# Strassen's seven products in the two feed-forward blocks of a hybrid encoder step

## The chip, the core and the metric

One core of a Trainium2 chip runs the whole step as one launch. The metric is the device time of a launch in microseconds (us). The core has TensorE (PE in the profile, its weight loads PEld), VectorE (DVE), ScalarE (ACT), GpSimd (POOL), and SyncE (SP), which here only starts transfers.

## What is computed

The reference is one layer of an encoder on 592 tokens (64 sample tokens, 16 meta tokens, 512 prompt tokens), with D_MODEL 1024 and D_FF 2816:

```python
def swiglu(x, w_in, w_out):
    a, b = jnp.split(x @ w_in, 2, axis=-1)
    return (jax.nn.silu(a) * b) @ w_out

h = h + 0.5 * swiglu(rmsnorm(h, norm_ffn1), ffn1_w_in, ffn1_w_out)
proj = rmsnorm(h, norm_mix) @ w_in          # then state space branch and attention branch
h = h + (sigmoid(g_ssm) * (o_ssm @ w_br_ssm) + sigmoid(g_attn) * (o_attn @ w_br_attn)) @ w_out
h = h + 0.5 * swiglu(rmsnorm(h, norm_ffn2), ffn2_w_in, ffn2_w_out)
y = rmsnorm(h, norm_final)
```

Only the two swiglu blocks concern us. The first handles 592 tokens, the second 576 (the meta tokens have no output).

## The kernel before, in words

Activations lie transposed: features on the 128 partitions, tokens along the free axis. A linear layer is a series of matmuls with a 128x128 weight tile stationary and one half of the tokens (296, in the second block 288) moving. For fp32 accuracy every operand is split into an upper part of type fp32r and the rest: weights `wh` and `wl`, activations `xah`/`xal` or `xbh`/`xbl`. Each block product is then three matmuls, wh·xh, wh·xl and wl·xh.

The unit of work is a duo: 256 weight columns, loaded by SP into one of two slots of `raw` (L604 and below). ScalarE rounds a slot into `wh` (L919), VectorE subtracts to get `wl` (L1324), and PE runs `unit` twice (L1718), once for each 128 output features. A duo into the hidden layer takes 128 columns of the a side and 128 of the b side: 2 units x 8 contraction tiles x 3 x 2 token halves = 96 matmuls. VectorE then multiplies both by the row scale `rs` (L1374, L1376), ScalarE applies Silu (L974), VectorE multiplies (L1378), and the hidden tile is split again (L976, L1330). The hidden layer's 22 tiles go in parts of 8, 8 and 6 (`THIRDS`): after each part four duos of w_out (6 matmuls for each tile and unit) add it into `h` (L1365). PSUM has 8 banks; duos take banks 0 to 3 and 4 to 7 in turn. Each engine runs its own list in order and waits on semaphores. Ahead of the first block the input is transposed while its first duo runs; the sums of squares for the norm are gathered by ScalarE (L939) and VectorE (L1347), summed over partitions by PE, and their root's reciprocal is `rs` (L1356).

GpSimd does nothing in either block; between them it computes quarters of `wl` (L808) and parts of the state space branch (L827, L849).

## Time and profile before

| | |
|---|---|
| time, median of 3 runs | 2026.74 us (2025.75 to 2026.93) |
| the profiled execution's own span | 2024.6 us |
| PE busy | 1975.7 us, 98% of the span, 14807 matmuls |
| VectorE, ScalarE, GpSimd busy | 927.0, 804.5, 428.6 us |
| moved by DMA | 190.06 MB, 94 GB/s on average |
| the two feed-forward blocks | about 16 to 459 us, and 1585 to 2004 us |

The page gives busy time by engine, the span in 40 slices, DMA queues, the chain of work that ended last, and groups of instructions by code line: how many, their union of busy time, the mean of one, and the engine's idle time ahead of them with what ended it. A matmul's own duration says little, since matmuls overlap; their number in a window gives the pace.

### The profile page before, as it was taken

How to read it: one execution, taken by the hardware profiler on the slowest of the kernel's cores; microseconds unless marked ns; L12 is line 12 of the kernel's file. 1: busy time of each engine (PE TensorE's matmuls, PEld its weight loads, DVE VectorE, ACT ScalarE, POOL GpSimd, SP SyncE). 2: the span in 40 equal slices, each digit the busy share in tenths (PEclk: the TensorE clock that was granted, in tenths of full speed). 3: DMA queues.
4: the chain of work that ended last, by engine and by line, in shares of the span. 5: the costliest groups of instructions: out<-in, count | busy, mean ns of one | idle time of the engine just before them, and what ended most of it. 6: DMA issues, size and time to landing. Idle time of an engine off the chain costs nothing. (4 is left out here: it accounts for less than half of the span.)

```text
span 2024.6 us, 36908 instructions
## 1 busy us (share of the span) xinstructions
PE 1975.7 (98%) x14807; PEld 1926.7 (95%) x14807; DVE 927.0 (46%) x1547; ACT 804.5 (40%) x1537; POOL 428.6 (21%) x516
## 2 busy tenths in 40 slices
PE   6999999997999999999999999999999999999997
PEld 6999999997899999999999999999999999999997
DVE  4433432457763466346635661214454543343343
ACT  5221221235565566546655664333223321221223
POOL 1000000005644264426432643232100000000000
PEclk9999999999999999999999999999999999999998
DMA  5222222213325222612161324315433223222222
GB/s 156 67 86 76 83 83 84 73 56 112 94 87 175 67 77 65 188 54 81 60 208 34 92 70 149 104 60 170 129 105 107 75 83 95 69 83 93 74 68 63
DMA packets 226659, 190.06 MB, mean 94 GB/s; under 512 B 10880, under 2 KB 214976, under 8 KB 225376
## 3 DMA queue, kind: packets, MB, share of 16 engines
q1 hardware_dynamic: 221568, 173.76, 28.6%
q0 software_dynamic: 4416, 14.32, 2.3%
q8 instruction: 89, 1.46, 0.3%
q14 instruction: 42, 0.34, 0.1%
q10 hardware_dynamic: 544, 0.17, 0.0%
HBM read 168.89 MB, written 19.33 MB: 93 GB/s over the span
## 5 line engine op out<-in xcount | busy, mean ns | idle before, releaser
L1718 PE MATMUL ps<-xah,wh 128*128 128x296 f32 (+1 forms) x2336 | 516.0, 302 | 7.0 <-DVE xal L1336 3.6
L1718 PE MATMUL ps<-xah,wl 128*128 128x296 f32 (+1 forms) x2336 | 514.5, 302 | 0.0
L1718 PE MATMUL ps<-xal,wh 128*128 128x296 f32 (+1 forms) x2336 | 509.3, 299 | 0.0
L1718 PEld LDWEIGHTS ps<-xah,wh 128*128 128x128 f32 x2336 | 377.3, 189 | 8.8 <-DVE xal L1336 3.8
L1718 PEld LDWEIGHTS ps<-xal,wh 128*128 128x128 f32 x2336 | 379.1, 189 | 0.0
L1718 PEld LDWEIGHTS ps<-xah,wl 128*128 128x128 f32 x2336 | 376.8, 189 | 0.1
L808 POOL TENSOR_TENSOR wl<-raw,wh 128x512 fp32r<-128x512 f32 (+1 forms) x184 | 232.5, 1271 | 406.6 <-ACT wh L927 406.3
L1718 PE MATMUL ps<-xbl,wh 128*128 128x288 f32 (+1 forms) x1312 | 282.6, 297 | 0.0
L1718 PE MATMUL ps<-xbh,wh 128*128 128x288 f32 (+1 forms) x1312 | 281.1, 295 | 1.0 <-DVE xbl L1330 1.0
L1718 PE MATMUL ps<-xbh,wl 128*128 128x288 f32 (+1 forms) x1312 | 280.7, 295 | 0.0
L919 ACT ACTIVATE wh<-raw 128x2048 fp32r<-128x2048 f32 x84 | 160.1, 1906 | 242.1 <-PE ps L1718 242.1
L1324 DVE TENSOR_TENSOR wl<-raw,wh 128x2048 fp32r<-128x2048 f32 x85 | 194.9, 2293 | 104.2 <-ACT wh L919 91.4
L1718 PEld LDWEIGHTS ps<-xbh,wl 128*128 128x128 f32 x1312 | 212.8, 190 | 0.0
L1718 PEld LDWEIGHTS ps<-xbh,wh 128*128 128x128 f32 x1312 | 210.6, 188 | 1.2 <-issue 1.2
L1718 PEld LDWEIGHTS ps<-xbl,wh 128*128 128x128 f32 x1312 | 209.7, 188 | 0.0
L1376 DVE TENSOR_TENSOR full<-ps,rs 128x592 f32<-128x592 f32 (+1 forms) x44 | 33.7, 766 | 225.3 <-PE ps L1718 225.2
L1730 PE MATMUL ps<-wh,xal 128*128 128x256 f32 (+1 forms) x440 | 128.0, 291 | 0.0
L1730 PE MATMUL ps<-wh,xah 128*128 128x256 f32 (+1 forms) x440 | 125.7, 286 | 1.2 <-ACT zr L1111 1.2
L1730 PE MATMUL ps<-wl,xah 128*128 128x256 f32 (+1 forms) x440 | 124.9, 284 | 0.0
L1365 DVE SCALAR_TENSOR_TENSOR h<-ps,h 128x592 f32 (+3 forms) x56 | 42.8, 764 | 160.2 <-PE ps L1718 160.0
L927 ACT ACTIVATE wh<-raw 128x512 fp32r<-128x512 f32 (+1 forms) x192 | 110.3, 591 | 0.2
L1549 DVE SCALAR_TENSOR_TENSOR cvt<-xp,parh,cvt 128x595 f32<-128x595 f32 x96 | 98.5, 1026 | 18.9 <-ACT cvt L1176 17.0
(280 smaller groups left out, 2427.9 us busy)
## 6 DMA issues: line engine op xcount, KB each, us to landing
raw<-in_ffn_w_in_dram SPq DMA_DIRECT2D x88, 512.0 KB, 4.9
raw<-in_w_in_dram SPq DMA_DIRECT2D x80, 512.0 KB, 4.7
raw<-in_ffn_w_out_dram SPq DMA_DIRECT2D x32, 512.0 KB, 4.0
brow<-acs_rows SPq DMA_DIRECT2D x8, 1184.0 KB, 6.9
raw<-in_w_br_ssm_dram SPq DMA_DIRECT2D x16, 512.0 KB, 4.0
raw<-in_ffn_w_out_dram SPq DMA_DIRECT2D x16, 384.0 KB, 3.5
bias<-bias_rows SPq DMA_DIRECT2D x32, 160.0 KB, 5.0
os_spill<-yT SPq DMA_DIRECT2D x8, 592.0 KB, 3.0
```

The source lines that it names most:

```text
L808: ins = pool.tensor_tensor(wl[:, slot, k, 0:cols], raw[:, slot, k, 0:cols], wh[:, slot, k, 0:cols].bitcast(F32), ALU.subtract)
L919: act.activation(wh[:, slot, :, 0:cols], raw[:, slot, :, 0:cols], ACT.Copy).then_inc(hi_ready, 1)
L927: act.activation(wh[:, slot, k, 0:cols], raw[:, slot, k, 0:cols], ACT.Copy).then_inc(hi_ready if c == 3 else hi_part, 1)
L1324: dve.tensor_tensor(wl[:, slot, :, 0:cols], raw[:, slot, :, 0:cols], wh[:, slot, :, 0:cols].bitcast(F32), ALU.subtract)\
L1365: dve.scalar_tensor_tensor(out=hm, in0=halves(b, half=half), scalar=0.5, in1=hm, op0=ALU.mult, op1=ALU.add)\
L1376: link(dve.tensor_tensor(in_halves(G["full"][:, n, :]), halves(4 * n + 2, half=half), rs, ALU.mult))
L1549: ins = dve.scalar_tensor_tensor(out=c, in0=xp[:, j, tap:tap + CO], scalar=parh[:, bass.ds(conv_tile(i, g, j) + 32 * tap, 1)], in1=c, op0= ...
L1718: ins = pe.matmul(bank(b + a, half), w[:, slot, k, j * P:(j + 1) * P], x[:, k, a * half:(a + 1) * half], start=(k == 0 and w is wh and x i ...
L1730: ins = pe.matmul(bank(b, 256, m), x[:, k, t * P:t * P + m], w[:, slot, k, :], start=(k == 0 and w is wh and x is xh), stop=(k == KT - 1 a ...
```

## The change

One level of Strassen's scheme (in Winograd's form) replaces the plain 2x2 block product in the duos marked fast. A fast duo is seen as weights in 2x2 blocks (two output tiles by two halves of the contraction) times activations in 2x2 blocks (two halves of the contraction by two halves of the tokens). Seven products (`PRODUCTS`) take the place of eight; each is 4 contraction tiles x 3 matmuls (into the hidden layer) or 3 x 3 (out of it). The parts of the hidden layer are 6, 6, 6 and 4; the last part's out duos and the very first duo stay plain. In a part of 6, hidden tiles 3, 4 and 5 ("late") also yield the block sums of the hidden activations with tiles 0, 1 and 2. Per feed-forward block: 21 fast and 1 plain duo in, 12 fast and 4 plain duos out.

Weights now fill 14 places of 512 columns, 7 in `wh` and 7 in `wl`, so each place is single: product p of the next duo can be prepared only after product p of the present one. GpSimd makes four weight sums per fast duo, two products with `rs`, and the sums of hidden activations (one, or three in a late duo); in out duos it adds into `h`. ScalarE copies four partial sums out of PSUM (`snap`) and rounds the weights in six instructions; VectorE computes the lower parts in six. The loops are unrolled. The core of the diff:

```diff
-THIRDS = [(0, 8), (8, 8), (16, 6)]
+PARTS = [(0, 6), (6, 6), (12, 6), (18, 4)]
+PLAIN = len(PARTS) - 1
+HALF_IN, HALF_OUT = 4, 3
+FAST, FAST_OUTS = 33, 12
...
+PRODUCTS = ((0, "B11", 3, True, 1), (1, "T1", 1, True, 2), (2, "T2", 3, False, 2), (3, "B22", 1, False, 3),
+            (4, "B21", 0, True, 4), (5, "T3", 3, False, 5), (6, "T4", 2, True, None))
+BATCHES = ((0, 1), (1, 2), (3, 1), (4, 1), (5, 1), (6, 1))
...
+                def sum_for(duo, p):
+                    hk, slot = duo.half_k, slots[duo.s]
+                    if duo.q > 1:
+                        pool.wait_ge(prod_done, 7 * (duo.d - 1) + p + 1)
+                    elif p > 3 or e:
+                        pool.wait_ge(lin_out, before_ffn[e] + 2 * (p > 3))
+                    if p == 1:
+                        pool.wait_ge(raw_ready[slot], 32 * (USES[e][slot] + duo.q // 2 + 1))
+                    a, b, op = {1: (quarter(slot, 2, 1, hk), quarter(slot, 2, 2, hk), ALU.add),
+                                2: (place(1, hk), quarter(slot, 1, 1, hk), ALU.subtract),
+                                3: (quarter(slot, 1, 2, hk), place(2, hk), ALU.subtract),
+                                5: (quarter(slot, 1, 1, hk), quarter(slot, 2, 1, hk), ALU.subtract)}[p]
+                    ins = pool.tensor_tensor(place(p, hk), a, b, op)
...
+                def first_difference(duo):
+                    j = duo.n
+                    pool.wait_ge(hid_made, 2 * duo.i + 2)
+                    pool.tensor_tensor(halfway(hlf[:, j, :], 2, half), halfway(full[:, duo.s, :], 2, half),
+                                       halfway(full[:, duo.s, :], 1, half), ALU.subtract).then_inc(t_made, 1)
...
+                for duo in duos:
+                    q, n, j = duo.q, duo.s, duo.n
+                    if q:
+                        first_sums(q + 1)
+                    if q == 1:
+                        first_difference(duos[0])
+                    if not duo.into:
+                        if duo.fast:
+                            m0, m1 = 2 * duo.n, 2 * duo.n + 1
+                            pool.wait_ge(snap_ready, 4 * duo.d + 3)
+                            pool.tensor_tensor(G["h"][:, m0, :], G["h"][:, m0, :], act[:, n, :], ALU.add).then_inc(h_added, 1)
+                            for t in (2, 1):
+                                if t == 1:
+                                    pool.wait_ge(snap_ready, 4 * duo.d + 4)
+                                h1 = halfway(G["h"][:, m1, :], t, half)
+                                pool.tensor_tensor(h1, h1, halfway(full[:, n, :], t, half), ALU.add).then_inc(h_added, 1)
+                            last_sum(q + 1)
+                        continue
+                    if duo.fast:
+                        pool.wait_ge(gated, duo.i + 1)
+                        for t in (2, 1):
+                            a = halfway(act[:, n, :], t, half)
+                            pool.tensor_tensor(a, a, halfway(G["rs"][:, :], t, half), ALU.mult).then_inc(scaled_ready, 1)
+                    if q and not duo.late:
+                        last_sum(q + 1)
+                    if duo.part == PLAIN or q == 0:
+                        continue
+                    if not duo.late:
+                        first_difference(duo)
+                        continue
+                    k = j - HALF_OUT
+                    stash = halfway(hlf[:, k, :], 2, half)
+                    pool.wait_ge(hid_made, 2 * duo.i + 1)
+                    pool.wait_ge(hid_ready, duos[q - HALF_OUT].hid + 2)
+                    pool.tensor_tensor(stash, halfway(full[:, n, :], 2, half), stash, ALU.subtract).then_inc(t_made, 1)
+                    last_sum(q + 1)
+                    pool.tensor_tensor(htlf[k][:, 2, :], halfway(full[:, n, :], 2, half),
+                                       halfway(hhf[:, k, :], 2, half), ALU.subtract).then_inc(t_made, 1)
+                    pool.wait_ge(hid_made, 2 * duo.i + 2)
+                    pool.wait_ge(hid_ready, duo.hid + 2)
+                    pool.tensor_tensor(stash, halfway(full[:, n, :], 1, half), stash, ALU.subtract).then_inc(t_made, 1)
...
+                def upper(duo, c):
+                    p, n = BATCHES[c]
+                    hk, slot = duo.half_k, slots[duo.s]
...
+                    if c == 0:
+                        act.wait_ge(raw_ready[slot], split_uses(slot))
+                    src = raw_place(slot, p, hk)
+                    if src is None:
+                        act.wait_ge(sums_ready, 3 * duo.d + {1: 1, 3: 2, 5: 3}[p])
+                        src = places(wlf, p, n, hk)
+                    act.activation(places(wh, p, n, hk), src, ACT.Copy).then_inc(hi_ready if c == 5 else wh_part, 1)
...
+                def snap(duo, which):
+                    prev = duos[duo.q - 2] if duo.q > 1 else None
+                    n = duo.s
+                    act.wait_ge(prod_done, 7 * duo.d + (1, 2, 3, 6)[which])
...
+                    dst = (halfway(actb[:, n, :], 1, half), halfway(full[:, n, :], 2, half),
+                           halfway(actb[:, n, :], 2, half), halfway(full[:, n, :], 1, half))[which]
+                    if which == 3 and duo.into:
+                        act.wait_ge(alpha_read, duo.f + 1)
+                    src = bank(duo.b + (1 if which == 1 else 3), half)
+                    act.activation(dst, src, ACT.Copy, scale=1.0 if duo.into else 0.5).then_inc(snap_ready, 1)
...
+                for duo in duos[1:]:
+                    q, prev = duo.q, duos[duo.q - 1]
+                    if duo.fast:
+                        snap(duo, 0)
...
+                        else:
+                            if prev.into:
+                                hidden_upper(prev, 1)
+                            next_upper(q, 4)
+                            next_upper(q + 1, 0)
+                            snap(duo, 1)
+                            if prev.into:
+                                hidden_upper(prev, 2)
+                            snap(duo, 2)
+                        after = duos[q + 1]
+                        if after.fast:
+                            next_upper(q + 1, *((3,) if q == 1 else (1, 2, 3)))
+                        else:
+                            split(slots[after.s], (prod_done, 7 * duo.d + 2), nk=4, to=after.s)
+                        if duo.into:
+                            silu(duo)
+                        snap(duo, 3)
+                        if duo.into:
+                            hidden_upper(duo, 0)
+                        next_upper(q + 1, 5)
+                        continue
...
+                def lower(duo, c):
+                    p, n = BATCHES[c]
+                    hk, slot = duo.half_k, slots[duo.s]
...
+                    src = raw_place(slot, p, hk)
+                    if src is None:
+                        src = places(wlf, p, n, hk)
+                    dve.tensor_tensor(places(wl, p, n, hk), src, places(wh, p, n, hk).bitcast(F32), ALU.subtract)\
+                        .then_inc(split_done if c == 5 else wl_part, 1)
...
+                def gate_a(duo):
+                    a = in_halves(actb[:, duo.s, :])
+                    if duo.fast:
+                        dve.wait_ge(snap_ready, 4 * duo.d + 3)
+                        dve.wait_ge(prod_done, 7 * duo.d + 5)
+                        link(dve.tensor_tensor(a, halves(duo.b, half=half), a, ALU.add))
+                        dve.tensor_tensor(a, a, rs, ALU.mult).then_inc(a_ready, 1)
...
+                def gate_b(duo):
+                    n = duo.s
+                    for t in (2, 1):
+                        b = halfway(full[:, n, :], t, half)
+                        if duo.fast:
+                            dve.wait_ge(snap_ready, 4 * duo.d + (2 if t == 2 else 4))
+                            dve.wait_ge(prod_done, 7 * duo.d + (6 if t == 2 else 7))
+                            ins = dve.tensor_tensor(b, b, bank(duo.b + (3 if t == 2 else 2), half), ALU.add)
+                            if t == 1:
+                                ins.then_inc(c_done, 1)
+                                dve.wait_ge(c_done, duo.i + 1)
+                            else:
+                                ins.then_inc(alpha_read, 1)
+                                dve.wait_ge(alpha_read, duo.f + 1)
+                            dve.wait_ge(scaled_ready, 2 * duo.f + 3 - t)
+                        elif t == 2:
+                            dve.wait_ge(gated, duo.i + 1)
+                        dve.tensor_tensor(b, b, halfway(actb[:, n, :], t, half), ALU.mult).then_inc(hid_made, 1)
...
+                def add_pair(duo, u):
+                    dve.wait_ge(prod_done, 7 * duo.d + (5, 7)[u])
+                    dve.wait_ge(h_added, 3 * duo.o + (1, 3)[u])
+                    hm = in_halves(G["h"][:, 2 * duo.n + u, :])
+                    dve.scalar_tensor_tensor(out=hm, in0=halves(duo.b + 2 * u, half=half), scalar=0.5, in1=hm, op0=ALU.mult, op1=ALU.add)\
+                        .then_inc(dve_free, 1)
+                    st.dve.up()
...
+                for duo in duos[1:]:
+                    q, prev = duo.q, duos[duo.q - 1]
+                    if duo.fast:
+                        if prev.into:
+                            hidden_lower(prev, 2)
+                        next_lower(q + 1, 0)
+                        if duo.into:
+                            gate_a(duo)
+                            if duos[q + 1].fast:
+                                next_lower(q + 1, 1, 2)
+                            else:
+                                split(slots[duos[q + 1].s], nk=4, to=duos[q + 1].s)
+                            gate_b(duo)
+                            hidden_lower(duo, 0)
+                            next_lower(q + 1, 3)
+                            hidden_lower(duo, 1)
+                        else:
+                            next_lower(q + 1, 1, 2)
+                            add_pair(duo, 0)
+                            next_lower(q + 1, 3)
+                            add_pair(duo, 1)
+                        next_lower(q + 1, 4, 5)
                         continue
...
+                def fast(duo, extra=None):
...
+                    first = not duo.into and duo.n == 0
+                    for p, name, b, start, ready in PRODUCTS:
+                        if ready is None:
+                            duo_split()
+                        else:
+                            pe.wait_ge(wl_part, 5 * duo.d + ready)
+                        if p in (2, 3, 5):
+                            pe.wait_ge(snap_ready, 4 * duo.d + {2: 1, 3: 2, 5: 3}[p])
+                        if duo.q == 1 and name in ("T1", "T4"):
+                            pe.wait_ge(xt_ready, 5 * e + (4 if name == "T1" else 5))
+                        if first:
+                            before_last, end = duos[duo.q - HALF_OUT - 1], duos[duo.q - 1]
+                            pe.wait_ge(hid_ready, {"B11": before_last.hid + 2, "T1": before_last.hid + 2, "B22": end.hid + 1,
+                                                   "T2": end.hid + 2, "B21": end.hid + 3, "T3": end.hid + 4, "T4": end.hid + 5}[name])
+                        for k in range(duo.half_k):
+                            for w, low in ((wh, 0), (wh, 1), (wl, 0)):
+                                ins = pe.matmul(bank(duo.b + b, half), weights_of(w, p, k), operand(duo, name, k, low),
+                                                start=(start and k == 0 and w is wh and low == 0), stop=(k == duo.half_k - 1 and w is wl), skip_group_check=not start)
+                        ins.then_inc(prod_done, 1)
...
```

## Rows read from the trace of the kernel before

**Rows 1.** The page: busy by engine, GpSimd and TensorE clock in 40 slices.
```profile
PE 1975.7 (98%) x14807; PEld 1926.7 (95%) x14807; DVE 927.0 (46%) x1547; ACT 804.5 (40%) x1537; POOL 428.6 (21%) x516
...
POOL 1000000005644264426432643232100000000000
PEclk9999999999999999999999999999999999999998
```
**Rows 2.** Windows inside each block: stretch, length, busy (instructions) by engine, clock, DMA.
```profile
100.00:400.00 300.00, 300.00 (x2198) 300.00 (x2197) 110.21 (x98) 63.25 (x53) 0.00 (x0) 1.00 0.27 80
1700.00:1900.00 200.00, 200.00 (x1512) 200.00 (x1512) 72.40 (x64) 41.43 (x33) 0.00 (x0) 1.00 0.29 84
```
**Rows 3.** PE's waits, longest first: line, waited for, us, times, longest.
```profile
PE ps L1797 <- POOL scanm L776: 12.2, 1, 12.2
PE ps L1797 <- DVE tstack L1518: 7.3, 1, 7.3
PE ps L1718 <- DVE xal L1336: 3.6, 4, 1.4
```
**Rows 4.** VectorE groups by shape: count, busy us, mean ns, idle before.
```profile
L1324 DVE TENSOR_TENSOR wl<-raw,wh 128x2048 fp32r<-128x2048 f32 x85 | 194.9, 2293 | 104.2 <-ACT wh L919 91.4 <-ACT wh L1042 12.4
...
L1376 DVE TENSOR_TENSOR full<-ps,rs 128x592 f32<-128x592 f32 x22 | 17.0, 774 | 116.2 <-PE ps L1718 116.2
```
**Rows 5.** ScalarE groups by shape, same columns.
```profile
L919 ACT ACTIVATE wh<-raw 128x2048 fp32r<-128x2048 f32 x84 | 160.1, 1906 | 242.1 <-PE ps L1718 242.1
L927 ACT ACTIVATE wh<-raw 128x512 fp32r<-128x512 f32 x160 | 98.1, 629 | 0.2
L974 ACT ACTIVATE act<-act 128x592 f32<-128x592 f32 x22 | 15.4, 700 | 72.6 <-DVE act L1374 72.6
L1132 ACT ACTIVATE gates<-ps 128x296 f32<-128x296 f32 x16 | 6.8, 422 | 0.0
```
**Rows 6.** GpSimd by source line: duration ns min/median/max.
```profile
L808 POOL TENSOR_TENSOR wl<-raw,wh x184: 725/1285/1850, 471.8 to 1376.6; 128x512 fp32r<-128x512 f32 x152, 128x256 fp32r<-128x256 f32 x32
```
**Rows 7.** The page's DMA issues: KB each, us from issue to landing.
```profile
raw<-in_ffn_w_in_dram SPq DMA_DIRECT2D x88, 512.0 KB, 4.9
```
**Rows 8.** Timeline around 574 and 622 us: start, us, engine, instruction.
```profile
573.37 0.83 DVE L1549 SCALAR_TENSOR_TENSOR cvt<-xp,parh,cvt 128x595 f32<-128x595 f32 x1
573.50 1.85 POOL L808 TENSOR_TENSOR wl<-raw,wh 128x512 fp32r<-128x512 f32 x1 [7.35 <-ACT wh L927]
574.24 1.75 DVE L1549 SCALAR_TENSOR_TENSOR cvt<-xp,parh,cvt 128x595 f32<-128x595 f32 x1
...
621.54 1.30 POOL L808 TENSOR_TENSOR wl<-raw,wh 128x512 fp32r<-128x512 f32 x1 [5.79 <-ACT wh L927]
622.01 1.37 DVE L1538 TENSOR_TENSOR wl<-raw,wh 128x512 fp32r<-128x512 f32 x1 [0.75 <-ACT wh L927]
```
**Rows 9.** VectorE by source line, between the blocks: duration ns min/median/max.
```profile
L1602 DVE TENSOR_TENSOR y<-ps,tokt x40: 412/424/426, 541.0 to 1211.1; 128x256 f32<-128x256 f32 x32, 80x256 f32<-80x256 f32 x8
...
L1607 DVE TENSOR_TENSOR y<-y x40: 422/426/1014, 541.7 to 1211.9; 128x256 f32<-128x256 f32 x32, 80x256 f32<-80x256 f32 x8
```
**Rows 10.** Timeline around 554 us, GpSimd and VectorE.
```profile
553.29 0.79 POOL L849 TENSOR_TENSOR xd<-xbt,tokt 128x256 f32<-128x256 f32 x1
553.84 2.02 DVE L1575 TENSOR_TENSOR mb<-eb,cbm 128x512 f32<-128x512 f32 x1
554.04 1.27 POOL L808 TENSOR_TENSOR wl<-raw,wh 128x512 fp32r<-128x512 f32 x1
```
**Rows 11.** Timeline of both blocks' openings, VectorE and PE.
```profile
31.31 0.54 PE L1718 MATMUL ps<-xah,wh 128*128 128x296 f32 x2 [1.05 <-DVE xal L1336]
34.57 6.05 DVE L1347 TENSOR_TENSOR ss<-ss,full 128x592 f32<-128x592 f32 x7
44.05 3.85 DVE L1356 RECIPROCAL rs<-rs 128x592 f32<-128x592 f32 x1 [0.32 <-ACT rs L944]
1586.82 0.81 DVE L1336 SCALAR_TENSOR_TENSOR xbl<-h,par,xbh 128x576 fp32r<-128x576 f32 x1
1602.65 3.75 DVE L1356 RECIPROCAL rs<-rs 128x576 f32<-128x576 f32 x1
```
**Rows 12.** Windows between the blocks, where PE stood twice; columns as in rows 2.
```profile
481.28:502.00 20.72, 13.76 (x102) 13.17 (x100) 17.36 (x18) 9.79 (x15) 13.58 (x14) 1.00 0.17 52
502.00:512.20 10.20, 6.87 (x24) 5.29 (x25) 8.96 (x19) 5.05 (x12) 2.50 (x2) 0.50 0.28 83
```

More of the change, by code:

```diff
@@ L90, in looped, with __init__, duos_of @@
         c.i, c.per, c.n = None, 0, b + p * iters
+class Duo:
+    def __init__(self, ffn, q, into, part, n, fast, before):
+        self.ffn, self.q, self.into, self.part, self.n, self.fast = ffn, q, into, part, n, fast
+        self.d, self.i, self.f, self.o, self.hid, self.made = before
+        self.half_k = HALF_IN if into else HALF_OUT
+        self.late = into and part != PLAIN and n >= HALF_OUT
+        self.b = 4 * (q % 2)
+        self.s = q % 2
+def duos_of(ffn):
+    d, i, f, o, hid, made, out = FAST * ffn, 22 * ffn, 21 * ffn, FAST_OUTS * ffn, (3 * 21 + 4) * ffn, 36 * ffn, []
+    for part, (_, nt) in enumerate(PARTS):
+        for into, count in ((True, nt), (False, 4)):
+            for n in range(count):
+                fast = len(out) > 0 if into else part != PLAIN
+                duo = Duo(ffn, len(out), into, part, n, fast, (d, i, f, o, hid, made))
+                out.append(duo)
+                d += fast
+                i += into
+                f += into and fast
+                o += fast and not into
+                if into:
+                    hid += 1 if part == PLAIN else 5 if duo.late else 2
+                    made += 0 if part == PLAIN else 3 if duo.late else 1
+    assert d == FAST * (ffn + 1) and f == 21 * (ffn + 1) and made == 36 * (ffn + 1) and hid == 67 * (ffn + 1)
+    return out
+FFN_DUOS = [duos_of(0), duos_of(1)]
+ADDED = 8 * len(PARTS)
+PRODUCTS = ((0, "B11", 3, True, 1), (1, "T1", 1, True, 2), (2, "T2", 3, False, 2), (3, "B22", 1, False, 3),
+            (4, "B21", 0, True, 4), (5, "T3", 3, False, 5), (6, "T4", 2, True, None))
+BATCHES = ((0, 1), (1, 2), (3, 1), (4, 1), (5, 1), (6, 1))
 class Stream:
@@ L336, in sem, with both @@
             return ctx.enter_context(nc.semaphore(name))
+        def both(name, shape, scope=ctx):
+            with ExitStack() as brief:
+                plain = sb(name + "_plain", shape, F32, brief)
+            return sb(name, shape, F32R, scope), plain
         h_spill = nc.dram_tensor("h_spill", [P, KT * TOK], F32).ap()
@@ L898, in _ @@
                     to += c1 - c0
+            for k in range(4):
+                input_sums(1, G2, k)
+            ffn(1, G2, (1, 0))
         @block.scalar
@@ L1825, in _ @@
             xr.up(KT)
[L1826 removed]
+            ffn(0, F1, (1, 1, 0), opening)
             xr.up(KT)
```

609 lines of the change are left out of this document (410 added, 199 removed).

## Prediction, made before the changed kernel was run

> **What bounds the kernel now.** I read the page first: PE is busy 98% of the span at nearly full clock, GpSimd is idle in both feed-forward blocks (the zeros at both ends of its digits) [rows 1]. The windows inside the blocks come next, since matmuls overlap and only their number gives a pace: 2198 in 300 us, 136.5 ns each with 296 columns, and 1512 in 200 us, 132.3 ns with 288; PE never idle, granted clock 1.00 [rows 2]. So the blocks (3168 matmuls each by the code) cost 432.4 and 419.1 us. PE's list of waits has two long entries outside the blocks and 3.6 us in the first opening [rows 3]. PE bounds the blocks; VectorE (37% of the window) and ScalarE (21%) have room.
>
> **What is removed.** A fast duo in has 84 matmuls for 96, a fast duo out 63 for 72: 11.5 us for 13.1, and 8.6 for 9.8. Per block 21 x 12 + 12 x 9 = 360 fewer, so 49.1 + 47.6 = 96.8 us if PE stays the bound.
>
> **What is added, by engine.** Alone, VectorE takes 2.29 us for 2048 columns and 0.774 for 592 [rows 4]: 1.04 ns a column and 0.16 fixed, hence 0.69 for 512, 1.23 for 1024, 0.47 for 296. A fast duo in has five lowerings of 512 and one of 1024 (4.69), gate_a 2 x 0.775, gate_b 4 x 0.47, and hidden lowerings of 296: two, in a late duo five; 9.0 and 10.4 us of 11.5. A fast duo out has 5.3 of 8.6. ScalarE, by its rows of 2048, 512, 592 and 296 columns [rows 5]: 5 x 0.63 + 1.05, four snaps of 0.42, Silu 0.70, two to five copies of 0.42: 7.4 to 8.7 us. GpSimd takes 1.285 us for 512 columns and 0.725 for 256 [rows 6], 2.19 ns a column, so 0.81 for 296, 1.46 for 592: four sums, two products with rs and one (late: three) sums of activations, 7.6 or 9.2 us. Each by itself fits. SP's loads land in 4.9 us [rows 7]; a slot is free about 5 us earlier than GpSimd's first sum of the next but one duo needs it, so they cost nothing unless VectorE falls behind, and then VectorE is the bound anyway.
>
> **The turn between VectorE and GpSimd.** They don't run side by side. Where GpSimd's subtraction at 573.50 met a VectorE instruction with two SBUF inputs that ended at 574.20, it ended at 575.35, 1.15 us after it; the next VectorE instruction began at 574.24 and ended at 575.99, 0.64 us after GpSimd. At 621.54 GpSimd had 1.30 us, and VectorE's 512-column subtraction ended 0.54 us after it: 1.37 us for the 0.69 it takes alone [rows 8]. One waits while the other streams; only the fixed parts overlap. A VectorE instruction with one input from PSUM isn't touched: 412 to 426 ns in 40 cases beside the same GpSimd work, while the same shape with both inputs in SBUF goes from 422 to 1014 [rows 9]. So a GpSimd instruction holds the turn for its duration less 0.14 (1.15 for 512 columns, 0.67 for 296, 0.86 for 384, 1.32 for 592), a VectorE one with two SBUF inputs for 1.04 ns a column (0.53, 0.31, 0.62 for 512, 296, 592).
>
> The Trainium skill ("SBUF — State Buffer", Who interferes with whom) states this: a VectorE instruction with two SBUF inputs contends with a GpSimd one that reads SBUF, and whoever starts first holds the shared ports for the whole instruction. It speaks against the change, and these traces agree. On order a row differs: VectorE began to wait at 553.84 and still let GpSimd's next instruction, begun at 554.04, go first, 2.02 us for its 0.69 [rows 10]; by the page alone one waiting would cost at most one hold.
>
> So the holds per duo, in the first block:
> - in, not late: GpSimd 4 x 1.15 + 3 x 0.67 = 6.6; VectorE 3.73 (weights) + 0.62 + 2 x 0.31 + 2 x 0.31 = 5.6; together 12.2
> - in, late: 7.95 + 6.5 = 14.5
> - in, last part: 5.9 + 5.6 = 11.5
> - out: 6.1 + 2.8 = 8.9
>
> PE needs 11.5 and 8.6. So the turn, not PE, bounds the fast duos. It can't be taken all the time either: GpSimd waits for Silu while VectorE does gate_a's first step from PSUM (0.7), and gate_b and the hidden tiles go to and fro between VectorE, GpSimd and ScalarE. Laying out one duo's queues in order with these durations, from gate_a to the next gate_a, I get 13.2 (not late), 15.5 (late), 12.9 (last part; there ScalarE's first snap of the next duo stands behind its wait for the hidden tile, and PE's third product waits for that snap), and 8.9 out. These I take. The bounds: the holds alone below; above, VectorE's whole time plus all GpSimd's holds less what VectorE reads from PSUM: 13.9, 16.7, 13.1, 9.9.
>
> First block: a part of 6 is 3 x 13.2 + 3 x 15.5 + 4 x 8.9 = 121.7; three of them with one plain first duo, 365; last part 4 x 12.9 + 4 x 6.55 (plain, 48 matmuls) = 77.8. Total 442.8 against 432.4: +10.4. Second block: holds for weights don't shrink with the tokens, so 13.1, 15.35, 12.8, 8.8 (and 12.7, 6.35 plain): 437.9 against 419.1, +18.8.
>
> **Openings.** In the first block PE runs without a gap from 31.31; VectorE ends the sums of squares at 40.6 and the reciprocal at 47.9 [rows 11], ahead of PE's need at 51. Now ahead of those sums VectorE also has one lowering (0.7), four of 888 columns (4.3) and one pair (1.9), with three GpSimd holds between (3.5), less the split that it had (2.3): they end at about 49. PE, which asks for them after the second product of duo 1 (41), stands some 8 us, and duo 2 waits again for the reciprocal and duo 0's gate. Such a stand may also cost clock: between the blocks PE was busy 13.8 of 20.7 us, with 7.3 us waited at one place [rows 3], and then ran 10.2 us at a granted 0.50, the lower of its levels, 1.2 GHz [rows 12]; ten us of matmuls at half pace are 5 us, which I weigh at half. I take +11 (5 to 18). In the second block VectorE ends its last activation tile at 1587.6 [rows 11] as before, but ScalarE's first snap of duo 1 stands behind the root and duo 0's Silu, and the latter behind the 3.75 us reciprocal; PE's third product waits for it: +5 (0 to 8). The unrolled loops I cost at nothing: the part between the blocks is unrolled already, and PE's waits there show none for code. At worst a few us. The gaps of 1 to 4 us a duo that I expect inside the blocks are left without a charge on the clock, as is the 3.6 us of waits in the first opening, where it stayed at 1.00.
>
> **Sum.** +10.4 + 18.8 + 16 = +45 on 2024.6, a span of 2069.8; the runs' median lies 2.1 above the span, so 2072 us.
>
> **The rivals.**
> 1. *The turn packs well* (the holds alone, 12.2/14.5/11.5/8.9). First block 420.2, second 415.3, together -16; with the openings 0: 2027, no change. For it: queues hold several instructions, and late duos could borrow from out duos. Against it: every weight place is single, and gate_a can't begin before PE's fifth product. Chance 0.17, spread over 2005 to 2045.
> 2. *Faster: the two engines miss each other.* If GpSimd's instructions fall where VectorE waits for PE, PE stays the bound, and only the openings are lost: -97 + 16 = -81, 1946 us. It decides where the holds of a late duo are under some 10.8 us, PE's 11.5 less the gate's 0.7; by rows they are 14.5. GpSimd's part would have to be 4.3 for 7.95. Chance 0.11, spread 1940 to 2005.
> 3. *VectorE's waits don't overlap with anything* (13.9/16.7/13.1/9.9), GpSimd going twice in a row as in [rows 10]: +39.6 and +47, with openings +103, 2130 us. If the gaps also halve PE's clock now and then, it ends there too. Chance 0.14, from 2098 up.
> 4. *The scheme doesn't save what it says*: matmuls as many, or slower, since each weight tile is now used once and not for two token halves in turn. Against it: the trace counts a load for every matmul already (14807 each) [rows 1]. Were the pace 10% worse, a duo in would take 12.6 and one out 9.5, still about the turn, so this hides behind the forecast. Chance 0.03, same time or above.
>
> **How the numbers follow.** The forecast has 0.55, 2045 to 2098. Faster by over 0.2% (4 us, about what a measurement of this kernel can tell from no change) takes rival 2 and nearly half of rival 1: 0.19. Within 0.2%: 0.05, from rival 1. Slower: 0.76. The range runs from 2008, which leaves out rival 2 and a little of rival 1, to 2112, which leaves out half of rival 3.
>
> **What would show it.** GpSimd's 512-column sums at 1.29 us alone but 1.6 to 1.9 in the mean; VectorE's 512-column lowerings well over 0.69 in the mean, its instructions from PSUM unchanged; VectorE's busy share in the blocks over 90%, PE's near 85%; PE waiting for VectorE's lowerings and ScalarE's snaps; PE's matmuls 720 fewer at the same pace where it runs; a late duo 2 us longer than an early one; out duos at PE's 8.6 to 9. I am wrong if VectorE's lowerings keep 0.69 beside GpSimd (rival 2), or if out duos and early duos run at PE's pace and only late ones don't (rival 1).

## The result, and the profile after

The changed kernel takes 2122.3 us (median of 4 runs, 2120.4 to 2123.6), 1.047 times the kernel before (95% interval 1.0457 to 1.0486). Slower was forecast, at 2072 us with a range of 2008 to 2112; the time is 50 us above the forecast and 10 above the range.

The page after, busy time, share of the span and number of instructions by engine, then the span in 40 slices (beside [rows 1]):

```profile
span 2121.3 us, 37219 instructions
...
PE 1930.2 (91%) x14087; PEld 1856.7 (88%) x14087; DVE 1393.8 (66%) x2151; ACT 1066.9 (50%) x2271; POOL 1071.1 (50%) x1024
...
PE   5788798889899999999999999999999789888787
...
DVE  5898989877765356346635661224555898989874
...
POOL 5578686852464345425432642232112578687760
```

The 720 matmuls are gone (14807 before), yet PE's digits fall from 9 to 7 and 8 in both blocks. Six-tile parts, 180 to 300 us, beside [rows 2] (columns as there):

```profile
180.00:300.00 120.00, 102.90 (x714) 99.26 (x714) 106.75 (x120) 61.28 (x125) 90.92 (x73) 0.97 0.24 71
```

714 matmuls in 120 us are 168 ns each where it was 136.5; PE is busy 86%, VectorE 89%, GpSimd 76%. PE's waits, beside [rows 3] (line, waited for, us in total, times, longest):

```profile
PE ps L2256 <- ACT full L1258: 37.9, 32, 1.4
PE ps L2256 <- DVE wl L1756: 35.7, 41, 5.5
PE ps L2256 <- ACT act L1258: 28.9, 24, 3.8
PE ps L2256 <- DVE htl L1803: 14.1, 3, 4.7
PE ps L2256 <- DVE hk L1803: 13.9, 3, 4.6
```

L1258 is ScalarE's snap, L1756 VectorE's weight lowering, and L1803 its lowering of a hidden tile, six times nearly 5 us: one for each six-tile part. Groups of VectorE and GpSimd in 80 to 430 us (count, busy us, mean ns, idle before), beside [rows 4, 6, 9]:

```profile
L1756 DVE TENSOR_TENSOR wl<-wl_plain,wh 128x512 fp32r<-128x512 f32 x32 | 45.0, 1408 | 2.5 <-ACT wh L1232 2.5
L1756 DVE TENSOR_TENSOR wl<-raw,wh 128x512 fp32r<-128x512 f32 x48 | 43.5, 923 | 0.0
...
L1795 DVE TENSOR_TENSOR full<-full,act 128x296 f32<-128x296 f32 x32 | 25.6, 799 | 2.3 <-POOL act L952 1.3
...
L1785 DVE TENSOR_TENSOR full<-full,ps 128x296 f32<-128x296 f32 x32 | 14.4, 451 | 0.0
```

```profile
L904 POOL TENSOR_TENSOR wl_plain<-raw 128x512 f32<-128x512 f32 x31 | 46.8, 1512 | 0.0
L952 POOL TENSOR_TENSOR act<-act,rs 128x296 f32<-128x296 f32 x32 | 35.1, 1116 | 41.4 <-ACT act L1262 41.4
```

Lowerings of 512 columns take 0.92 or 1.41 us for 0.69 alone; the 296-column product with both inputs in SBUF 0.80, the sum of the same shape with one in PSUM 0.45. GpSimd's sum takes 1.51 for 1.285.

**Where the time went.** All of it but 0.9 us ahead of the first matmul lies in the two blocks: the first takes 491.7 us for 443.0 (+48.7), the second +47.4, by the first and last matmul of each; the stages between are only shifted. Read duo by duo from the starts of PE's matmuls, in the first block:

| | forecast, us | measured, us |
|---|---|---|
| duo in, not late | 13.2 | 12.9 (first of a part), 13.3 |
| three late duos | 46.5 | 13.3 + 13.3 + 15.2 = 41.8 |
| first duo out of a part | 8.9 | 16.0 to 16.2 |
| the other duos out | 8.9 | 9.5 |
| a whole part of six | 121.7 | 126.0, 126.3 |
| last part | 77.8 | 80.8 |
| openings (first three duos of each block), over the periods above and over what the kernel before lost there | +11, +5 | +22.3, +11.6 |

In the first duo out PE stands 4.7 us ahead of the third product (5.0 from one matmul's start to the next), here in the timeline (start, duration, engine, line) and in two windows of the same duo:

```profile
137.81 1.16 DVE L1756 TENSOR_TENSOR wl<-raw,wh 128x384 fp32r<-128x384 f32 x1
138.89 0.46 DVE L1803 TENSOR_TENSOR htl<-hl_plain,hth 128x296 fp32r<-128x296 f32 x1
...
139.49 0.59 PE L2256 MATMUL ps<-hth,wh 128*128 128x296 f32 x1 [4.71 <-DVE htl L1803]
```

```profile
136.10:142.90 6.80, 3.41 (x14) 3.44 (x15) 6.80 (x9) 3.71 (x10) 5.34 (x6) 0.50 0.02 4
142.90:147.20 4.30, 4.30 (x33) 4.30 (x33) 3.32 (x4) 2.20 (x4) 3.77 (x4) 1.00 0.56 185
```

PE needs a sum of the last late tile that VectorE lowers at 138.89, with a weight lowering ahead of it. PE stands from 134.8 to 139.5. From 136.1 its granted clock is 0.50 (1.2 GHz) for 6.8 us, and the 14 matmuls in that stretch start 247 ns apart where the others start 136 ns apart: 1.6 us more.

The first opening, timeline of VectorE and of GpSimd (beside [rows 11]):

```profile
36.88 0.53 DVE L1727 SCALAR_TENSOR_TENSOR xtl_plain<-h,par,xtl_plain 128x296 f32<-128x296 f32 x1 [1.50 <-POOL xtl_plain L880]
...
37.89 0.68 DVE L1756 TENSOR_TENSOR wl<-raw,wh 128x512 fp32r<-128x512 f32 x1
38.49 7.94 DVE L1734 TENSOR_TENSOR xtl<-xtl_plain,xth 128x888 fp32r<-128x888 f32 x4
46.36 2.89 DVE L1756 TENSOR_TENSOR wl<-wl_plain,wh 128x1024 fp32r<-128x1024 f32 x2
49.17 6.92 DVE L1698 TENSOR_TENSOR ss<-ss,hh_plain 128x592 f32<-128x592 f32 x7
```

```profile
39.21 2.13 POOL L904 TENSOR_TENSOR wl_plain<-raw 128x512 f32<-128x512 f32 x1
41.41 2.01 POOL L904 TENSOR_TENSOR wl_plain<-wl_plain,raw 128x512 f32<-128x512 f32 x1
```

Four lowerings of 888 columns take 7.94 us against four GpSimd sums at 2.0 to 2.1 us: 1.98 us a pair, the streams of both one behind the other. The sums of squares end at 56.1 where the forecast had 49 and the kernel before 40.6. VectorE comes to the first weight lowering only at 37.89: ahead of it stand the sums of the input's block halves (L1727), the last ones waiting for GpSimd's (L880), 1.5 us in the row shown.

The granted clock of both openings, the second one's window behind the first's:

```profile
16.00:89.00 73.00, 50.86 (x300) 48.34 (x301) 54.26 (x62) 41.79 (x69) 30.98 (x24) 0.86 0.21 55
1634.00:1686.00 52.00, 42.09 (x278) 40.95 (x277) 43.90 (x49) 25.74 (x44) 26.27 (x21) 0.90 0.17 48
```

In the first it is 0.50 from 47.3 to 61.0 and from 71.2 to 78.0 us, with 50 matmuls at 247 ns: 5.5 us. In the second it is 0.50 for 10.2 us in two stretches, with 40 matmuls at 240 ns for 132: 4.3 us.

### The profile page after: what moved, and what is told of

Its sections match the earlier page's. It is cut to its first block and busy times, and to the rows that moved or that the text cites. A ratio compares the mean times of both kernels' runs of the same rounds, so it can differ in the third digit from the quotient of the medians.

```text
span 2121.3 us, 37219 instructions
## 1 busy us (share of the span) xinstructions
PE 1930.2 (91%) x14087; PEld 1856.7 (88%) x14087; DVE 1393.8 (66%) x2151; ACT 1066.9 (50%) x2271; POOL 1071.1 (50%) x1024
## 5 line engine op out<-in xcount | busy, mean ns | idle before, releaser
L2189 PE MATMUL ps<-xah,wh 128*128 128x296 f32 (+1 forms) x1376 | 308.6, 306 | 11.9 <-DVE xal L1687 7.4
L1756 DVE TENSOR_TENSOR wl<-wl_plain,wh 128x512 fp32r<-128x512 f32 (+3 forms) x198 | 253.1, 1305 | 49.4 <-POOL wl_plain L904 26.7
L1232 ACT ACTIVATE wh<-wl_plain 128x512 fp32r<-128x512 f32 (+3 forms) x198 | 142.7, 721 | 196.3 <-POOL wl_plain L904 182.9
L2189 PEld LDWEIGHTS ps<-xah,wh 128*128 128x128 f32 x1376 | 223.0, 191 | 13.9 <-DVE xal L1687 6.4
L2189 PEld LDWEIGHTS ps<-xal,wh 128*128 128x128 f32 x1376 | 224.0, 190 | 0.0
L2189 PEld LDWEIGHTS ps<-xah,wl 128*128 128x128 f32 x1376 | 222.7, 190 | 0.1
L904 POOL TENSOR_TENSOR wl_plain<-raw 128x512 f32<-128x512 f32 (+1 forms) x132 | 187.1, 1425 | 12.6 <-PE ps L2256 12.0
L2256 PE MATMUL ps<-xth,wh 128*128 128x296 f32 (+1 forms) x504 | 156.3, 310 | 37.5 <-ACT act L1258 28.9
L1756 DVE TENSOR_TENSOR wl<-raw,wh 128x512 fp32r<-128x512 f32 (+1 forms) x198 | 182.1, 937 | 0.2 <-DVE ss L1698 0.2
L2256 PE MATMUL ps<-xth,wl 128*128 128x296 f32 (+1 forms) x504 | 152.7, 303 | 0.0
L2256 PE MATMUL ps<-xtl,wh 128*128 128x296 f32 (+1 forms) x504 | 151.8, 301 | 0.0
L2256 PEld LDWEIGHTS ps<-xth,wh 128*128 128x128 f32 x504 | 97.7, 194 | 46.2 <-issue 35.7
L2201 PE MATMUL ps<-wh,xah 128*128 128x256 f32 (+1 forms) x440 | 125.6, 286 | 1.1 <-ACT zr L1457 1.1
```

The lines of the kernel that those rows point to most:

```text
L904: ins = pool.tensor_tensor(place(p, hk), a, b, op)
L1232: act.activation(places(wh, p, n, hk), src, ACT.Copy).then_inc(hi_ready if c == 5 else wh_part, 1)
L1756: dve.tensor_tensor(places(wl, p, n, hk), src, places(wh, p, n, hk).bitcast(F32), ALU.subtract)\
L2189: ins = pe.matmul(bank(b + a, half), w[:, slot, k, j * P:(j + 1) * P], x[:, k, a * half:(a + 1) * half], start=(k == 0 and w is wh and x i ...
L2201: ins = pe.matmul(bank(b, 256, m), x[:, k, t * P:t * P + m], w[:, slot, k, :], start=(k == 0 and w is wh and x is xh), stop=(k == KT - 1 a ...
L2256: ins = pe.matmul(bank(duo.b + b, half), weights_of(w, p, k), operand(duo, name, k, low), start=(start and k == 0 and w is wh and low == 0 ...
```

## Experiments

Times are medians; ratios are to the kernel before, on the same chip. Each diff shows the core of the edit, with gaps marked by three dots.

**GpSimd writes only.** Each two-input operation of GpSimd in the blocks becomes two fills of its output.

```diff
+            def timed(out, a, b, op):
+                link(pool.memset(out, 0.001))
+                return pool.memset(out, 0.001)
...
-                    ins = pool.tensor_tensor(place(p, hk), a, b, op)
+                    ins = timed(place(p, hk), a, b, op)
```

> The changed kernel, but in the feed-forward blocks each sum, product and difference of GpSimd is replaced by two fills of the same output one behind the other (the second signals). Their combined time is about that of the operation, but they read nothing of SBUF. Left out: what GpSimd computes there; waits, signals and order are as in the changed kernel. Theory (the turn): GpSimd's reads are what holds VectorE up, so VectorE's 512-column lowerings go back to about 0.7 us and its two-input 296-column products to about 0.47, the fast duos fall to 11.5 to 12.0 us in and 9 to 9.5 out, and the kernel to 1950 to 2010 us. Rival A (the chain): the duos are long because each weight place is single and ScalarE, VectorE and GpSimd wait for each other in turn, whoever reads what: the time stays above 2090 us. Rival B (the turn is for writes too): VectorE's durations stay as long as now, and so does the time.

Measured 1972.3 us, ratio 0.973 (0.971 to 0.974): 150 us under the changed kernel. Window and VectorE group, 180 to 300 us:

```profile
180.00:300.00 120.00, 119.21 (x869) 118.49 (x868) 82.22 (x142) 73.22 (x147) 71.20 (x169) 1.00 0.33 96
```

```profile
L1760 DVE TENSOR_TENSOR wl<-raw,wh 128x512 fp32r<-128x512 f32 x22 | 14.6, 685 | 0.0
...
L1799 DVE TENSOR_TENSOR full<-full,act 128x296 f32<-128x296 f32 x14 | 6.5, 467 | 0.5
```

Every wait, signal and place is as in the changed kernel, and PE runs at 138 ns: duos in 11.6 us, out 8.6, the first out of a part 9.4. VectorE is busy 1138.6 us for 1393.8. What held it was GpSimd's reading of SBUF; the order of work and the single weight places hold PE hardly at all in the six-tile parts (in the last part duos in take 12.1 us). A pair of fills is shorter than the operation (1.05 us for 1.285 at 512 columns), which the next run bounds.

**One fill for two.** The same with one fill for each operation.

```diff
-                link(pool.memset(out, 0.001))
                 return pool.memset(out, 0.001)
```

> As the run with two fills, but one fill for each operation of GpSimd, so that GpSimd's own time is about half. Left out: what GpSimd computes there. Theory (the turn): GpSimd's own time is not what the duos wait for, so this is within 15 us of the run with two fills, and what is left over PE's pace is the chain of waits (the openings, the first duo out of each part, the third product of each duo out). Rival A (the chain, with GpSimd's time in it): this is over 30 us faster than the run with two fills.

Measured 1967.8 us, 0.971 (0.969 to 0.973), 4.5 us less for half of GpSimd's time: its own time is not waited for. Most of what is left over PE's pace lies in the openings: the first three duos of the first block take 63.5 us (64.1 with two fills, 72.1 in the changed kernel, 49.7 before).

**GpSimd reads one tile.** The same with a copy in place of the fill. The rows are groups in 80 to 430 us.

```diff
-                return pool.memset(out, 0.001)
+                return pool.tensor_copy(out, a)
```

> The changed kernel, but in the feed-forward blocks each operation of GpSimd on two tiles is a copy of its first tile: it reads SBUF once and writes it once. Left out: what GpSimd computes there. Theory A (only a GpSimd instruction with two SBUF inputs holds the turn): VectorE's 512-column lowerings stay at 0.68 us and the time is that of the run with one fill, 1965 to 1975 us. Theory B (any read of SBUF by GpSimd holds it for as long as it lasts): the lowerings of 512 columns go up to 0.9 to 1.3 us, and with copies of about 0.6 to 0.9 us the time lies between, 1990 to 2060 us.

Measured 1990.1 us, 0.982 (0.981 to 0.984).

```profile
L1759 DVE TENSOR_TENSOR wl<-raw,wh 128x512 fp32r<-128x512 f32 x56 | 44.7, 814 | 0.0
...
L1788 DVE TENSOR_TENSOR full<-full,ps 128x296 f32<-128x296 f32 x40 | 18.2, 454 | 0.3
```

```profile
L875 POOL COPY wl_plain<-raw 128x512 f32<-128x512 f32 x55 | 39.2, 712 | 34.6 <-PE ps L2259 34.2
```

Theory B holds in kind: the lowerings go from 0.685 to 0.81 us, less than it said, and 22 us come back against the run with one fill. One read is enough to hold the turn; a copy is short (0.71 us), so it holds it for less.

**The weight sums on VectorE.**

```diff
-                    ins = pool.tensor_tensor(place(p, hk), a, b, op)
+                    ins = dve.tensor_tensor(place(p, hk), a, b, op)
```

> The changed kernel with the four sums of weight blocks of each duo moved from GpSimd to VectorE, in among its lowerings; the whole computation is done. Theory (the turn): a GpSimd sum of 512 columns holds the turn for 1.15 us and a VectorE one for 0.53 to 0.6, so each fast duo needs 2.2 to 2.5 us less of it; a duo in falls from 13.3 to 11.5 to 12, and 66 fast duos give 2000 to 2040 us. Rival A (the chain, or VectorE's own time): VectorE has 4 x 0.69 = 2.8 us more to do in a duo, 11.8 alone and still waits for GpSimd's products and differences between; a duo stays at 13 us or more, and the time above 2100 us.

Measured 2089.7 us, 1.031 (1.029 to 1.032): 33 us less, between the two. The holds are shorter, but VectorE now has the sums itself (busy 1414.6 us), and GpSimd's products and differences still meet it: 34 of 84 lowerings of 512 columns in 80 to 430 us take 1.06 us in the mean. The theory's main step failed: duos in did not fall from 13.3 us to 12 but took 13.9, as rival A said. What got shorter are the duos out (8.6 us for 9.5, the first of a part 11.6 to 14.2 for 16) and the first duo in of a part (11.6 for 12.9).

**Everything on VectorE.** The products with `rs`, the differences and the sums into `h` follow.

> The changed kernel with everything that GpSimd does in the fast duos on VectorE: the weight sums, the products with the reciprocal root, the differences of hidden tiles and the sums into h; the whole computation is done, and GpSimd is left with the input's sums in the opening. Theory (the turn): no instruction is held up by the other engine, and a duo takes VectorE's own time: by 0.53 to 0.69 us for 512 columns and 0.31 to 0.47 for 296, some 11.5 to 12.5 us in, 13 late, 9.3 out: 1990 to 2050 us. Rival A (VectorE is then the bound): the fixed part of each of its instructions counts in full, 13.2 us in and 15 late, and the time is 2110 us or more.

Measured 2059.2 us, 1.016 (1.014 to 1.018), 63 us less.

```profile
180.00:300.00 120.00, 110.28 (x778) 107.55 (x777) 114.49 (x209) 66.77 (x138) 0.00 (x0) 0.99 0.27 80
```

```profile
L1682 DVE TENSOR_TENSOR wl<-raw,wh 128x512 fp32r<-128x512 f32 x54 | 36.0, 685 | 0.0
```

Not one lowering is held up, duos in take 12.75 us and duos out 8.6, but VectorE is busy 114.5 of 120 us. Neither expectation was right in size: the duos take VectorE's own time, as rival A said, but 12.75 and not 13.2, since its instructions start some 0.08 us before the one ahead has ended. The first duo out still takes 13.5 us, with a stand of 3.65.

**The late tile's sums earlier.** In a late duo the upper half is finished, summed and lowered before `gate_b` of the lower half.

```diff
+                            if duo.late:
+                                gate_b(duo, (2,))
+                                late_sums(duo, 0)
+                                hidden_lower(duo, 0)
+                                gate_b(duo, (1,))
```

> The kernel with everything on VectorE, and in each late duo the upper half of the hidden tile is finished, summed and split before its lower half is begun; TensorE asks for the last late tile only ahead of the third weight tile of a product. Nothing is left out. In the kernel with everything on VectorE the first duo out of each of the six parts stands 3.65 us at its third product and takes 13.5 us for 8.6. Theory (the stand is the chain behind the last late tile, in the order in which VectorE does it): the first duos out fall to 9.5 to 10.5 us, 18 to 24 us in all: 2035 to 2042 us. Rival (VectorE has that much work in a part whatever its order): the stand moves to other duos and the time stays within 6 us of 2059.

Measured 2060.7 us, 1.016: no gain; the rival holds. The first duo out fell to 11.5 us, and the time came back in the two late duos ahead (13.9 and 14.1 for 13.0 and 14.0) and the duo out behind (9.35 for 8.6). With VectorE busy 95% the stand is work, not order.

**The root applied once.** On the kernel of the run before, `h` is multiplied by the root ahead of the first part's outputs and by its reciprocal behind the last.

```diff
-                            a = halfway(actb[:, n, :], t, half)
-                            dve.tensor_tensor(a, a, halfway(G["rs"][:, :], t, half), ALU.mult)
...
+                    if duo.part == 0:
+                        for m in (m0, m1):
+                            link(dve.tensor_tensor(G["h"][:, m, :], G["h"][:, m, :], G["ss"][:, :], ALU.mult))
```

> The kernel before this one, and the reciprocal root is applied once to the linear half of the hidden tiles: h is multiplied by the root ahead of the first part's outputs and by its reciprocal behind the last, and the two products of 296 columns in each duo in are gone from VectorE (84 in all), for 32 of 592 columns in duos out, where it has room. The result is the same up to rounding. Theory (VectorE's own time bounds the duos in, 12.1 of 12.75 us): each gets 0.8 to 1.0 us shorter, down to 11.8, and with what the 32 products cost the kernel gets 20 to 38 us faster than the one before it, about 2008 us. Rival (the chain from VectorE over ScalarE's snaps to TensorE's third product bounds them): under 8 us.

Measured 2036.2 us, 1.004 (1.003 to 1.006), 24.5 us less: two instructions of 0.47 us fewer on VectorE make duos in 11.9 us for 12.75. VectorE bounds them.

**The squares earlier.**

```diff
+                for m in {4: (0, 1), 5: (2,), 6: (3,), 7: (4, 5)}.get(f, ()):
+                    square(m)
...
-            ffn(0, F1, (1, 1, 0), opening)
+            ffn(0, F1, (0, 16, 4), opening)
```

> The kernel before this one, and in the first block's opening the squares and their sum are made while the tiles of h arrive (VectorE stands there and waits for GpSimd's input sums), TensorE adds them up within duo 0, and the root and the reciprocal come ahead of duo 1's gates. Nothing is left out. Theory (the opening is long because the sums of squares stand behind the input's sums and lowerings): duos 0 to 2 of the first block, which take 25.7, 24.6 and 17.6 us with everything on VectorE, lose the 5.0 us at the sum of squares and the 5.4 us at the start of duo 2, 8 to 12 us in all, about 1998 us. Rival (VectorE has that much to do before duo 2 in any order): under 4 us.

(The 25.7 us for duo 0 in that text is the changed kernel's; with everything on VectorE it took 27.0.) Measured 2032.9 us, 1.003 (1.002 to 1.004), 3.4 us less; the ratios' intervals overlap, the times of the two kernels do not (2034.7 to 2036.9, and 2031.8 to 2034.2). That is within the rival's 4 us. By the trace duo 1 takes 7.8 us less, duo 2 the same, and duo 0 3.2 more, where PE waits longer for VectorE's input tiles: 4.6 us less for the three. Most of VectorE's work only moved.

**Duos out plain again, on the changed kernel.**

```diff
-                fast = len(out) > 0 if into else part != PLAIN
+                fast = len(out) > 0 and into
```

> The changed kernel with its duos out undone: they are plain again, with eight block products, so GpSimd makes no sums of hidden tiles or into h, and VectorE splits one hidden tile of 592 columns per duo in; duos in are by seven products with GpSimd's four weight sums and two products with the reciprocal root. Nothing is left out. Theory (by rows of the changed kernel the duos out gave nothing: 18 of them 9.5 us and six 16.1 us with the stand, for 24 x 9.8 plain): -32 us there, some 3 us less per part in the late duos in and 0.4 in each other one, in all 2050 to 2070 us. Rival (the duos out did gain, and what is lost lies in the duos in and the openings alone): the same as the changed kernel or up to 29 us more, 2115 to 2150.

Measured 2044.4 us, 1.009 (1.007 to 1.010): 78 us less than the changed kernel, although 216 matmuls came back. Duos in fell too, from 13.3 us to between 12.1 and 13.1, more than the theory had. With the hidden differences and their lowerings gone, GpSimd meets VectorE less and VectorE has less to do; no run separates the two. The duos out by seven products lost time.

**Duos out plain, on the kernel of the earlier squares.**

```diff
-                fast = len(out) > 0 if into else part != PLAIN
+                fast = len(out) > 0 and into
...
+                if again == 0:
+                    link(dve.tensor_tensor(hm, hm, in_halves(G["ss"][:, :]), ALU.mult))
```

> The kernel with the shorter opening (everything on VectorE, the root applied once), with its duos out undone: plain, eight block products, as in the kernel before; no sums of hidden tiles. The scaling of h stands in duos out, where VectorE has room. Nothing is left out. Theory (VectorE's work and not TensorE bounds the duos in; without the hidden tiles' sums and lowerings it has 11.3 us in a duo, under TensorE's 11.57): 42 duos in of 11.6 to 11.8, 32 out of 9.8 and 6.5, no stand at a boundary and none for the scaling: 1998 to 2012 us, under the kernel before. Rival (ScalarE's snaps and hidden copies in a row set the duos in, whatever VectorE has to do): duos in stay at 12.3 us or more and the time above 2025 us.

Measured 2006.1 us (2005.6 to 2007.4), 0.989 (0.988 to 0.991): 21 us under the kernel before, as the theory had it.

```profile
168.00:216.00 48.00, 47.66 (x345) 46.88 (x344) 44.16 (x70) 26.04 (x48) 0.00 (x0) 1.00 0.29 83
```

Duos in, 168 to 216 us: 139 ns a matmul, VectorE 92% busy and just under PE. Duos in take 11.6 us, duos out 9.8.

**The second opening's Silu behind the snaps**, on the changed kernel and on the one just told.

```diff
-                    silu(duos[0])
...
-                            if not last:
-                                silu(prev)
+                            silu(prev)
...
-                    gate_b(duos[0])
```

> The changed kernel, and in the second block's opening the Silu of duo 0 stands behind ScalarE's second snap of duo 1, and VectorE's second gate step of duo 0 behind its lowerings for duo 1, as the first block has it. Nothing is left out. Theory (the prediction's term for this opening: TensorE's third product waits for a snap that stands behind Silu and the reciprocal): the stand of some 6 us at the third product of duo 1 goes and 3 to 6 us of the time with it, 2116 to 2119 us; the first block is untouched. Rival (the stand only moves to duo 2, since VectorE and GpSimd have the same work before it): under 1.5 us.

> The kernel with plain duos out, everything on VectorE and the root applied once, with the same two moves in the second block's opening. Nothing is left out. Theory: here VectorE has less to do behind the opening, so the 5.9 us stand at the third product of duo 1 goes nearly whole: 4 to 6 us, 2000 to 2002 us. Rival: the stand moves to duo 2, under 1.5 us.

Measured 2120.0 us, 1.046 (1.045 to 1.048), and 2007.8, 0.991 (0.989 to 0.992). On the changed kernel the third product's stand is gone and duo 1 falls from 19.5 to 15.0 us, with a new stand of 3.8 at its fifth. The granted clock stayed at 1.00 there, for 0.90:

```profile
1634.00:1686.00 52.00, 42.37 (x308) 40.77 (x306) 49.58 (x56) 28.72 (x51) 30.63 (x24) 1.00 0.17 47
```

The profiled executions differ by 5.0 us, but the medians by 2.4, inside both intervals, so the gain is not settled. On the other one duo 1 took 2.1 us less and duo 2 3.5 more: the stand moved, as the rival said.

## Why the prediction was off

**Right: what bounds the duos.** The turn between VectorE and GpSimd takes PE's place. The writes-only run shows it: 150 us go with GpSimd's reads alone. "What would show it" held: 720 matmuls fewer, lowerings well over 0.69, PSUM instructions unchanged (0.45), PE 86% (forecast near 85), VectorE 89% (forecast over 90). GpSimd's commonest sum of 512 columns was 1.51 us in the mean, under the forecast 1.6 to 1.9. The early duo was forecast at 13.2 us and took 13.3.

The runs take the mechanism apart further. GpSimd's writes beside VectorE's two-input instructions cost those nothing (0.685 us), and one read of SBUF is enough to hold them (0.81). The Trainium skill ("SBUF — State Buffer", Who interferes with whom) states just this: such a VectorE instruction contends with a GpSimd one that reads SBUF, and not with one that only writes it. These runs agree.

**Wrong: the first duo out of a part.** "8.9 out" was worked out for a duo out among its like. The boundary, where its third product needs the sums of the tile that the last late duo has just made, was not in the sum. Six of them cost 44 us over the forecast, about half of it in each block. Over PE's own 8.6 us the first one lost 7.4: 4.9 the stand, 1.6 the half clock behind it, 0.9 a wait for a weight lowering ahead of the second product. "Left without a charge on the clock" was wrong at this place. The stand, too, comes from the turn: with GpSimd writing only, this duo takes 9.4 us. Without GpSimd but with its work on VectorE it takes 13.5, so it is VectorE's time that counts there.

**Wrong: the openings.** +11 and +5 were +22.3 and +11.6. The holds were sized well at one place: four lowerings of 888 columns and three holds were put at 4.3 + 3.5 = 7.8 us and took 7.94. The term that failed is what stands ahead of them. The forecast let VectorE begin its lowerings where the kernel before had its split (about 32.4 us), and had nothing for the sums of the input halves on VectorE and GpSimd: VectorE began at 37.9, 5.5 us later. The pair and the squares were held up too (2.89 us for 1.9, 6.92 for 6.05). These make the 7.4 us from 49 to 56. PE then stood at three places, 4.1 us ahead of the second product of duo 1, 6.4 at the squares and 5.7 ahead of duo 2, where the forecast had "some 8" and a wait for the reciprocal; duo 0 took 25.7 us for 22.4; and the half clock took 5.5 us for the 2.5 that were charged.

The writes-only run divides the rest. In the first block its three duos take 64.1 us, so of the 22.3 us 8.0 are the turn and 14.3 are there without GpSimd's reads (VectorE begins its lowerings at 37.6 there too). The forecast's 11 had 3.5 us of holds and some 7.5 of other work, so both came out at about twice what was charged. In the second block that run takes 45.4 us for 51.5: of the 11.6 us some 5.5 are the engines' own, about the +5 that was charged, and 6.1 are the turn, for which this opening had no term. That the second opening's stand is the snap behind Silu was right in mechanism (it goes when Silu is moved) and of little use: VectorE's work is the next bound.

**Wrong the other way: late duos.** 46.5 us were forecast for three, 41.8 came. Only the third took 15.2, so a late duo is not 2 us longer than an early one. I read it so that a part of their work goes on during the next duos, and the last late duo and the first duo out pay for it; the run with the late tile's sums earlier fits that (what the first duo out gained came back in the duos beside it) but does not prove it.

**Smaller terms.** Other duos out took 9.5 for 8.9: the fourth product starts some 0.95 us behind the matmul ahead of it, for a weight lowering of VectorE in most of them and a snap in the others. The last part took 80.8 for 77.8.

Sum for the first block: opening +11.3, first duos out +21.6, other duos out +5.4, last part +3.0, late duos -14.0, together +27.3 against 27.3 missed (48.7 less 21.4). The second misses 23.6: some +14.4 in three parts (125.0 and 125.6 for 120.5), +2.9 in the last part (80.8 for 76.6, less 1.3 that the kernel before lost at its end too), +6.6 in the opening, 23.9. These sums are from one profiled execution.

**The rivals.** Rival 3 (waits that don't overlap, 2130 us) came nearest in time, by other terms than its own: it had the early duos at 13.9 and the late ones at 16.7. Rival 2 (the engines miss each other, 1946) is about what the writes-only run shows when they can't meet, 1972. Rival 1 did not occur, and the scheme saves what it says (rival 4): PE keeps its pace where nothing holds it.

## What to carry to other kernels

Before moving two-input work to an idle GpSimd, ask whether VectorE is at work on SBUF at the same time: here the cheaper place for a sum of 512 columns was VectorE itself, 0.6 us for a hold of 1.15. A scheme that trades TensorE work for additions pays only where the engine that adds keeps room under TensorE's time: half of the scheme (duos in by seven products, duos out plain, all on VectorE, the row scale applied once) gives 2006 us, the whole of it 2122 or at best 2033. And a sum over periods needs its boundaries: the first item after a phase change, and the opening, lost 78 us together where the forecast had charged 16.

## What the runs showed of the hardware

- A GpSimd fill of 512 columns takes 0.53 us and a copy 0.71 beside VectorE's work, where the sum takes 1.285 alone and 1.51 in the changed kernel.
- Where both engines have work queued they alternate one for one: 1.98 us a pair of an 888-column lowering (four took 4.69 us with GpSimd writing only) and a 512-column sum (1.285 alone).
- In each first duo out PE stood 4.6 or 4.7 us. Its granted clock fell to 0.50 from 0.9 to 3.5 us into the stand (1.3 us in the first) and stayed there for 6.8 us, which cost 1.4 to 2.6 us. With GpSimd writing only that duo ran at 1.00. In the kernel before, too, the 0.50 of [rows 12] began at 502.0, inside the wait of 7.3 us that ended at 505.3, and not behind it as the prediction has it.
